# Products of ones with the identity between the last modulation tiles and behind the turned shift rows

### Which function is being tuned?

```python
mod_x = jax.nn.silu(c) @ ada_w[l] + ada_b[l]
shift_x, scale_x, gate_x = jnp.split(mod_x[:, None, :], 3, axis=-1)
hx = _rmsnorm(x, norm_g[l]) * (1 + scale_x) + shift_x
...
qkv_x, gates_x, extra_x = _project_even(hx, win_even[e], gate_b_even[e], conv_qk_even[e])
qkv_c, gates_c, extra_c = _project_even(hc, win_even[e], gate_b_even[e], conv_qk_even[e])
...
x = x + gate_x * y_x
```

### Which lines change?

A helper issues products of a 128x128 tile of ones with the 128x128 identity, in f32, into the first PSUM bank; nothing reads them. Eight follow each of the modulation tiles 9 to 15 (56 in all), and twenty follow the turned shift rows. The wait until the first three PSUM pairs have been read moves from behind the turned shift rows to behind the turned scale rows, so that the bank is free when the products are written.

```diff
             pe.wait_ge(pad_set, 1)
+            def idle_products(n):
+
+                for _ in range(n):
+                    pe.matmul(bank[0][:, 0:P], ones[:], ident[:], start=True, stop=True)
+
             for n in range(2 * KB):
                 ada_block(n)
                 if n == KB:
                     turn_rows(0)
+                    RT.all_read(pe)
+                if n > KB:
+                    idle_products(8)
             turn_rows(1)
-            RT.all_read(pe)
+            idle_products(20)
```

### Where does the old version spend its time?

One profiled execution on the slowest core, in us unless ns is written; L12 is line 12 of the kernel. 1 busy time (PEld: TensorE's weight loads), 2 busy tenths in 40 slices (PEclk: granted clock), 3 DMA queues, 4 the chain that ended last, 5 costly groups with the idle time before them and its releaser, 6 DMA issues.

```text
span 851.3 us, 12948 instructions; the slowest of 8 cores (844.1 to 851.3 us)
## 1 busy us (share of the span) xinstructions
PE 788.9 (93%) x4676; PEld 685.6 (81%) x4676; DVE 479.7 (56%) x629; ACT 305.5 (36%) x481; POOL 239.9 (28%) x162
## 2 busy tenths in 40 slices
PE   4859999899999999799999999999998889999996
PEld 2528899799899798789997696886875789999882
DVE  2867434694575575527454486585577734299202
ACT  4633310422361122633365265175285043221001
POOL 0034110411234411620244526328227145300000
PEclk9988999999999899999999999999999989999998
DMA  8993236335843556733322034033130324899970
GB/s 255 332 304 106 81 142 204 118 125 155 216 137 124 151 172 189 244 131 117 100 79 71 1 99 172 26 101 147 50 100 0 103 93 126 246 319 322 332 284 25
DMA packets 35162, 129.85 MB, mean 153 GB/s; under 512 B 3842, under 2 KB 5514, under 8 KB 33948
## 3 DMA queue, kind: packets, MB, share of 16 engines
q1 hardware_dynamic: 34524, 123.78, 45.8%
q10 hardware_dynamic: 576, 5.24, 2.1%
HBM read 116.95 MB, written 12.06 MB: 152 GB/s over the span
## 4 chain that ended last, share of the span: by engine, by line
PE 54%; DVE 17%; DMA 11%; DVEq 5%; issue 4%; ACT 4%; POOL 2%; POOLq 1%; SPq 1%; ACTq 1%
PE ps L784 9%; PE ps L786 9%; PE ps L785 9%; PE ps L1086 6%; DMA ada<-in_ada_w 5%; PE ps L1093 4%; PE ps L1222 3%; PE ps L1192 3%; PE ps L883 2%; DVE acc L1613 2%; DMA w_raw<-in_tiles 2%; DMA v_scratch<-v_tok 2%; PE ps L1205 2%; DVEq L1940 2%; DMA xh_raw<-xh_scratch 2%
## 5 line engine op out<-in xcount | busy, mean ns | idle before, releaser
L473 POOL TENSOR_TENSOR w_lo<-w_raw,w_hi 128x1024 fp32r<-128x1024 f32 x66 | 171.0, 2599 | 424.0 <-ACT w_hi L1243 420.3
L1243 ACT ACTIVATE w_hi<-w_raw 128x1024 fp32r<-128x1024 f32 x74 | 76.4, 1054 | 62.8 <-DMA w_raw<-in_tiles 46.5
L784 PE MATMUL ps<-hw,w_hi 128*128 128x368 f32 (+1 forms) x256 | 89.1, 348 | 7.4 <-POOL w_lo L473 6.8
L784 PE MATMUL ps<-w_hi,h_hi 128*128 128x256 f32 (+1 forms) x320 | 91.6, 286 | 0.0
L786 PE MATMUL ps<-w_hi,h_lo 128*128 128x256 f32 (+1 forms) x320 | 91.0, 284 | 0.0
L785 PE MATMUL ps<-w_lo,h_hi 128*128 128x256 f32 (+1 forms) x320 | 90.9, 284 | 0.0
L786 PE MATMUL ps<-hw,w_lo 128*128 128x368 f32 (+1 forms) x256 | 86.0, 336 | 0.0
L785 PE MATMUL ps<-hw,w_hi 128*128 128x368 f32 (+1 forms) x256 | 85.9, 336 | 0.0
L1086 PE MATMUL ps<-p_buf,v_tok 128*128 128x368 f32 (+7 forms) x320 | 74.5, 378 | 10.7 <-DVEq L2004 10.6
L1086 PEld LDWEIGHTS ps<-p_buf,v_tok 128*128 128x128 f32 x320 | 53.4, 190 | 35.4 <-issue 17.5
L1613 DVE SCALAR_TENSOR_TENSOR acc<-ada,c_silu,acc 128x1024 f32<-128x1024 f32 x28 | 44.2, 1578 | 32.7 <-DMA ada<-in_ada_w 30.1
(11 more groups left out here) (261 smaller groups left out, 1592.6 us busy)
## 6 DMA issues: line engine op xcount, KB each, us to landing
w_raw<-in_tiles SPq DMA_DIRECT2D x74, 512.0 KB, 4.0
w_two<-in_tiles SPq DMA_DIRECT2D x28, 1024.0 KB, 19.3
ada<-in_ada_w SPq DMA_DIRECT2D x32, 512.0 KB, 4.3
ada_buf<-in_ada_w SPq DMA_DIRECT2D x16, 512.0 KB, 18.6
x_raw<-in_x_tok SPq DMA_DIRECT2D x8, 512.0 KB, 12.6
st_scratch<-st SPq DMA_DIRECT2D x16, 192.0 KB, 5.6
v_raw<-st_scratch SPq DMA_DIRECT2D x6, 512.0 KB, 6.2
xh_scratch<-xh_t SPq DMA_DIRECT2D x6, 512.0 KB, 3.7
```

Source lines behind the costliest of these rows:

```text
L473: return eng.tensor_tensor(w_lo[s][:], w_raw[s][:], w_hi[s][:].bitcast(F32), ALU.subtract)
L784: pe.matmul(dst, ah, bh, start=start, stop=False)
L1243: act.activation(w_hi[SLOT[n]][:], w_raw[SLOT[n]][:], ACT.Copy).then_inc(w_high, 1)
```

### How fast was the old version?

| Quantity | Before |
|---|---|
| time, median of 3 runs | 853.74 us (853.06 to 859.65) |
| time of the profiled execution | 852.87 us |
| its span, slowest core (core 3) | 851.3 us (cores 844.1 to 851.3) |
| TensorE matmul busy | 788.9 us (93%) |
| VectorE busy | 479.7 us (56%) |
| ScalarE busy | 305.5 us (36%) |
| GpSimd busy | 239.9 us (28%) |
| TensorE's share of the chain that ended last | 54% |
| mean granted TensorE clock, by core | 0.977 to 0.984 of full speed |

### What was predicted before the run?

TensorE was not the limit where the change acts, but nearly gapless behind it. Keys starting 8 to 9 us later, less 2.3 us for the clock and 1 us for later waits, gave 859.0 us, range 854.5 to 862.5 us.

### What happened to the run time?

Slower: a run takes 1.4% more time than it did.

The changed kernel took 866.71 us (median of 4 runs, 863.64 to 867.59) against 854.31 us for the kernel before (median of 4 runs, 853.06 to 859.65): a ratio of 1.0141, 95% interval 1.0105 to 1.0178. It is slower by 12.4 us. The profiled execution took 866.41 us; the spans of its cores are 854.3 to 864.9 us. On the two other chips on which the experiments ran, one die (four cores) showed a lower mean clock than the other in nearly every run, mostly 0.91 to 0.96 against 0.96 to 0.99 of full speed, of the kernel before too, so beside the time of all eight cores each experiment gives the slowest core of the other die.

The account below looks back on a forecast made before the run.

Parts of the forecast that it names:

- The 56 products add 12.5 us ahead of the turned shift rows: Between the modulation tiles: products at 0.22 us each add 12.5 us, so the turned shift rows end near 68.5 us.
- A warm start can give back 2.3 us: At the first keys: full clock instead of 0.50 saves 2.3 us and hardly more on the first twelve matmuls.
- The twenty take 4.5 us and are not hidden completely: Behind the turned shift rows: twenty products take 4.5 us, partly exposed because the keys' inputs should be there by then.
- About 6 us on a core where the last tile was awaited: First keys end about 6 us later there, instead of 6 to 7 us, since part of the products fills that wait.
- Most of the shift reaches the end, less 1 us: Behind the keys: TensorE is 93% busy, so most delay reaches the end; later transfer waits shorten it by 1 us.

### Why was the prediction wrong?

It forecast 859.0 us, with 854.5 to 862.5 us as the range; the kernel took 866.71 us. The direction was right, and so was the main mechanism, products that delay the keys in TensorE's own order. Its price for the stretch between the tiles was too low, and a second fall of the clock was missing.

**The main cause of the loss** is TensorE's own time in its own order: 56 unread products and the tiles that they pull apart stand ahead of the turned shift rows and the first keys (the first matmuls of the key projection), and nothing overlaps them. With the 56 between the tiles and without the twenty behind the turned rows the kernel took 884.32 us beside 872.1 us for the kernel before on the same chip, 12.2 us more, and 11.6 us more on the four cores with the higher clock; the whole change costs 12.4 us (9.9 us when it was run once more on a third chip; why it is less there is not shown). With the 20 behind the turned rows alone those four cores took 856.9 us beside 857.9 us: no loss. With all 76 behind the turned rows, so that the high and low parts of the rows were ready when the keys began, they were still 9.9 us over the kernel before: late inputs are not needed for the loss.

**"The 56 products add 12.5 us ahead of the turned shift rows": the step that failed.** It priced the products at 0.223 us, from a row where eight stand next to each other, and let the tiles (modulation tiles, blocks of `ada_w` of two matmuls each) keep their 3.63 us for seven. In the changed kernel a tile between products takes 0.98 us in place of 0.52 us (7 x 0.46 = 3.2 us more), and a group of eight products 1.98 us in place of 1.78 us (7 x 0.20 = 1.4 us more). A wait of 0.85 us for ScalarE's copy, which stood ahead of the turned rows, is filled in return. On core 3 it took 20.7 us from tile 9 to the turned rows, where the forecast had 3.63 + 0.85 + 12.5 = 17.0 us: 3.7 us too little. With the 56 gathered into one group ahead of the tiles the same stretch took 17.2 us, so the forecast would have fitted that arrangement. With 16 products behind each pair of tiles a pair took 0.99 us, as a tile alone: tiles that write different quarters of the output partitions run side by side, and products between them undo that. The row of the kernel before held the hint: 28 records in 3.63 us is 0.13 us each, while one record takes 0.59 us.

The Trainium skill, page "TensorE: Matmul & The Clock Gate", section "Part 3: Packing small matmuls — row/col tiling", says that matmuls that fill only a part of the array, addressed to different tiles of 32x32 of it, run at the same time; the trace agrees, with 0.99 us for two tiles and 0.98 us for one. The Trainium skill, page "TensorEngine Tiling (Array Packing)", section "Key Properties", says that "Changing tiling mode (not just tile) drains the TensorE". That fits what is seen here, that the products start only 0.98 us behind a lone tile's start, when its last record is nearly done; a run that separates the drain from the lost overlap was not made.

**A second fall of the clock was not foreseen.** On four of eight cores, the slowest among them, the granted clock was 0.57 to 0.66 of full speed between 50 and 54 us, while TensorE was busy. On the core that set the time eight products took 3.39 us in place of 1.98 us and the tile behind them 1.16 us in place of 0.98 us, 1.6 us more. On these four cores the clock had also been low earlier, at 0.72 between 40 and 46 us. The traces of the variants show when it happens, if not why. In the four traces with groups of products between the tiles, 13 of 32 cores had the early fall, and exactly these 13 had the second. In the four traces without such groups (the kernel before, the twenty alone, the 56 gathered, all 76 behind) 9 cores had the early fall, and on none of them did the clock fall between 50 and 54 us.

**"A warm start can give back 2.3 us": right.** The first twelve matmuls of the keys took 2.31 us in place of 4.61 us, and from the start of the keys to the next step the cores take 29.2 instead of 31.2 us (medians).

**"The twenty take 4.5 us and are not hidden completely": right.** They took 4.47 us on core 3, and without them, the 56 left in place, the keys started 1.3 us earlier behind the turned rows, while 2.2 us were then lost to the clock.

**"About 6 us on a core where the last tile was awaited": wrong.** It expected a smaller loss there than on core 3, as part of the products fills the wait. From tile 9 to the step behind the keys core 3 lost 10.7 us, and cores 0 and 1, where TensorE had waited for tiles, 11.8 and 12.5 us. There the stretch from the start of the turned shift rows to the keys, in which the twenty go, had been shorter to begin with: 6.8 and 7.2 us where core 3 had 9.6 us; behind the change it is 6.2 us on every core.

**"Most of the shift reaches the end, less 1 us": right but for the 1 us, which is not shown.** By the medians of the cores the stretch from tile 9 to the step behind the keys grew by 11.6 us and the span by 11.7 us. The rest of the kernel behind that step took 1.6 us less, but tile 9 had started 1.3 us later, ahead of any product, so nothing shows that the later waits took up part of the delay.

**The range was too narrow** because it left room only for delay that gets absorbed, and for none in the price of the products. With the 3.7 us that the stretch between the tiles took over its forecast, 859.0 us becomes 862.7 us, and with the second fall of the clock 864.3 us. Of the 2.4 us that are left, 0.6 us are the kernel before itself (854.31 in place of 853.74 us); the rest is not assigned to one cause.

### What carries over to other kernels?

Work put on TensorE to keep its clock up is free only in a stretch in which the engine would idle. Between operations that run back to back it costs all of its own time, and more where those operations use parts of the array side by side: price the neighbours by what one costs alone, not by their average. Compare the price with what the clock can return at most, here 2.3 us against 20.7 - 3.6 = 17.1 us. Look also at where the idle stretch ends: with products that stopped 2.65 us before the next real matmul, the clock fell within its first microseconds.

### What did the runs show of the hardware?

- One modulation tile (two f32 matmuls of 32 columns by 512) alone took 0.98 us, two tiles next to each other 0.99 us, seven in a row 3.63 us, at full clock.
- An unread f32 product of 128x128 by 128 took 0.227 us in an unbroken group of 56, and 0.248 us in groups of eight between tiles, both at full clock.
- With the 20 products behind the turned rows alone, the clock fell behind an idle stretch of 2.65 us on core 1, and it fell 1 to 2 us after the next matmuls had begun, not within the gap (granted clock 1.00 in 58 to 62 us, 0.57 in 62 to 66 us). Behind an idle stretch of 1.24 us on core 2 it was 1.00 in 62 to 66 us. No run shows the gap to be the cause by itself.
- The clock also fell while TensorE was busy without a gap in the records (0.66 in 50 to 54 us on core 6 of the changed kernel). Why is not shown; it happened only in the kernels with groups of products between the tiles, on 13 of their 32 traced cores.
- Unread products did not always keep the clock. With the 56 gathered ahead of the tiles, the twenty behind the turned rows ran at a granted clock of 0.57 in 66 to 70 us on core 0 and took 6.34 us, where core 1 had 1.00 and took 4.71 us. The only idle time ahead of them was 0.85 us.
- GpSimd's two low parts of the weights took 4.67 us in the changed kernel, where VectorE was busy 0.99 of 5 us beside them, and 8.39 us in the kernel before, where VectorE worked through much of them. GpSimd's spans are rough, and no run isolated this.
